# Layer 1's convolution stage with its two branch gates as one Strassen pair, and eight modulation tiles moved to the first merge stage

## The edit

The weight tiles of a layer 1 turn are streamed in another order: attention gate `W[0]`, `w_att_o` `W[1]`, recurrence gate `W[2]`, gate half of `glu` `W[3]`, `w_gla_o` `W[4]`, value half of `glu` `W[5]`. The two branch gates are computed as one Strassen pair: with the 256 tokens split in two halves of 128 (`left`, `right`) and the input channels in even and odd chunks, seven products of 4 matmuls with 128 columns stand in place of two `project`s. VectorE makes four sums of the weight tiles per turn (`late_sums`) and, once in the stage, four sums of the input (`sum_blocks` to `late_t`). ScalarE copies intermediate results out of the accumulating bank (`hold`), VectorE adds the pieces (`late_first`, `late_corner`, `late_gate_cross`).

The loops are shifted: a turn of TensorE's loop closes the pair of turn s, runs the gate half of `glu`, `w_gla_o` and the value half, and then opens the pair of turn s + 1 and runs its `w_att_o`. VectorE's loop makes the sums for turn s + 1 first, then `glu` and the taps of turn s, between which the additions for the pair of turn s + 1 stand at fixed places. After the last turn of the loop `late_end` runs `glu` and the 31 taps of turn 7 alone.

The eight modulation tiles leave the stage: they are computed in `merge1`, at the end of the turns in `MERGE_ADA`, and loaded into the unused context half of `MX`. In `conv_norm` of layer 1 the gates go to other banks.

```diff
+MERGE_ADA = (4, 5, 7, 8, 9, 11, 12, 13)
+ADA_TURNS = {"merge1": (8, 0, 1), "out1": (2, 0, 4), "down1": (4, 0, 5), "attend": (3, 0, 4), "attend_last": (3, 0, 4), "up2": (10, 0, 2),
+             "attend1": (2, 0, 4), "attend1_last": (2, 0, 4)}
...
+        late_t = [SQF[:, i * 512:(i + 1) * 512].rearrange("p (c t) -> p c t", c=KC // 2) for i in range(4)]
+        late_gate, late_gate_held, late_two = work(3072, S), work(1856, 2, P), work(3584, S)
+        near, far = slice(0, P), slice(P, S)
...
+            def conv_halves():
+
+                def product(out, w, b, first=False):
+                    for c in range(KC // 2):
+                        m = pe.matmul(out, w[:, c, :], b[:, c, :], start=first and c == 0, stop=c == KC // 2 - 1,
+                                      skip_group_check=not first)
+                    return m
+
+                def open_pair(s, j, begins=False):
+                    acc, top, cross = (bank[5 - 3 * j + i][:, 0:P] for i in range(3))
+                    a, sums = W[3 * j], conv_w[j]
+                    pe.wait_ge(*s.before(f"acc_taken{j}"))
+                    pe.wait_ge(*s.done(f"loaded{3 * j}"))
+                    if begins:
+                        pe.wait_ge(*s.earlier("state1", 0))
+                    product(acc, a[:, EVEN, :], H[:, EVEN, left], first=True).then_inc(*s.tick(f"p1{j}"))
+                    if begins:
+                        pe.wait_ge(*s.earlier("scored", 0))
+                        pe.wait_ge(*s.before(f"mixed{j}"))
+                        project(s, 3 * j + 1, bank[j][:, 0:S], XS, src=Y2[j], tick=False)
+                        pe.wait_ge(*s.earlier("r_taken", 0))
+                        pe.wait_ge(*s.earlier("head_rstd", 0))
+                    pe.wait_ge(*s.before(f"first_taken{j}"))
+                    product(top, a[:, ODD, :], H[:, ODD, left], first=True).then_inc(*s.tick(f"p2{j}"))
+                    pe.wait_ge(tally.sem("t_summed"), CONV_SUMS + 2)
+                    pe.wait_ge(*s.done(f"p1_held{j}"))
+                    pe.wait_ge(*s.done(f"w_summed{j}", 1))
+                    product(acc, sums[1], late_t[1]).then_inc(*s.tick(f"v2{j}"))
+                    pe.wait_ge(*s.before(f"cross_taken{j}"))
+                    pe.wait_ge(*s.done(f"w_summed{j}", 3))
+                    product(cross, sums[0], late_t[0], first=True).then_inc(*s.tick("unit"))
+                    pe.wait_ge(tally.sem("t_summed"), CONV_SUMS + 3)
+                    pe.wait_ge(*s.done(f"v2_held{j}"))
+                    for c in range(KC // 2):
+                        m = pe.matmul(acc, sums[2][:, c, :], late_t[2][:, c, :], start=False, stop=c == KC // 2 - 1,
+                                      skip_group_check=True)
+                        if begins and c == 0:
+                            m.then_inc(*s.tick("unit"))
+                    m.then_inc(*s.tick(f"v3{j}"))
+
+                def mix(s, j):
+                    pe.wait_ge(*s.before(f"mixed{j}"))
+                    project(s, 3 * j + 1, bank[j][:, 0:S], XS, src=Y2[j])
+
+                def close_pair(s, j):
+                    acc, cross = bank[5 - 3 * j][:, 0:P], bank[7 - 3 * j][:, 0:P]
+                    pe.wait_ge(tally.sem("t_summed"), CONV_SUMS + 4)
+                    pe.wait_ge(*s.done(f"v3_held{j}"))
+                    pe.wait_ge(*s.done(f"loaded{3 * j + 2}"))
+                    product(acc, W[3 * j + 2][:, ODD, :], late_t[3]).then_inc(*s.tick("unit"))
+                    pe.wait_ge(*s.done(f"corner_taken{j}"))
+                    product(cross, conv_w[j][3], H[:, ODD, right]).then_inc(*s.tick(f"c12{j}"))
+
+                def rest(s):
+                    close_pair(s, 0)
+                    pe.wait_ge(*s.before("glu"))
+                    project(s, 3, bank[2][:, 0:S], XS)
+                    mix(s, 1)
+                    project(s, 5, bank[3][:, 0:S], XS)
+
+                def middle(s, following):
+                    rest(s)
+                    open_pair(following, 0)
+                    mix(following, 0)
+
+                return lambda s: open_pair(s, 0, begins=True), middle, rest
...
+            def conv_halves(s):
+
+                def hold(j, made, to):
+                    act.activation(to, bank[5 - 3 * j][:, 0:P], ACT.Copy).then_inc(*s.tick(f"{made}_held{j}"))
+
+                def sigmoid(ap, name, src=None, scale=1.0):
+                    act.activation(ap, ap if src is None else src, ACT.Sigmoid, scale=scale).then_inc(*s.tick(name))
+
+                act.wait_ge(*s.done("p10"))
+                act.wait_ge(*s.before("corner_taken0"))
+                hold(0, "p1", late_gate_held[:, 0, :])
+                act.wait_ge(*s.done("first_taken0"))
+                sigmoid(late_gate[:, near], "gate_sig0")
+                act.wait_ge(*s.done("v20"))
+                act.wait_ge(*s.before("cross_taken0"))
+                hold(0, "v2", late_gate_held[:, 1, :])
+                act.wait_ge(*s.done("v30"))
+                hold(0, "v3", late_gate_held[:, 0, :])
+                act.wait_ge(*s.done("corner_taken0"))
+                sigmoid(late_two[:, far], "gate0", scale=-1.0)
+                act.wait_ge(*s.done("unit", 2))
+                act.wait_ge(*s.before("mixed1"))
+                sigmoid(late_two[:, near], "acc_taken0", src=bank[5][:, 0:P], scale=-1.0)
+                act.wait_ge(*s.done("cross_taken0"))
+                sigmoid(late_gate[:, far], "gate_sig0")
+                act.wait_ge(*s.done("unit", 3))
                 act.wait_ge(*s.before("glu"))
-                act.activation(conv_sg[:, 0:n], bank[1][:, 0:n], ACT.Sigmoid).then_inc(*s.tick("glu_sig"))
-                for b in range(2):
-                    act.wait_ge(*s.done("unit", 2 + 2 * b))
-                    act.wait_ge(*s.before(f"mixed{b}"))
-                    act.activation(sg2[:, b, 0:n], bank[2 + 2 * b][:, 0:n], ACT.Sigmoid).then_inc(*s.tick(f"gate{b}"))
+                sigmoid(conv_sg[:, 0:S], "glu_sig", src=bank[2][:, 0:S])
...
+                    if t in MERGE_ADA:
+                        ada_tile("merge1", MERGE_ADA.index(t), 0)
+                        ada_keep("merge1", MERGE_ADA.index(t))
...
+            def late_sums(f, j):
+                a, sums, made = W[3 * j], conv_w[j], f"w_summed{j}"
+                b = W[3 * j + 2]
+                dve.wait_ge(*f.done(f"loaded{3 * j}"))
+                dve.wait_ge(*f.done(f"loaded{3 * j + 2}"))
+                dve.wait_ge(*f.before(f"c12{j}"))
+                dve.tensor_tensor(sums[0], b[:, EVEN, :], b[:, ODD, :], ALU.add).then_inc(*f.tick(made))
+                dve.wait_ge(*f.done(made, 0))
+                dve.tensor_tensor(sums[1], sums[0], a[:, EVEN, :], ALU.add).then_inc(*f.tick(made))
+                dve.tensor_tensor(sums[2], a[:, EVEN, :], b[:, EVEN, :], ALU.add).then_inc(*f.tick(made))
+                dve.wait_ge(*f.done(made, 1))
+                dve.tensor_tensor(sums[3], sums[1], a[:, ODD, :], ALU.add).then_inc(*f.tick(made))
+
...
+            def late_taps(s, low, high):
...
+            def late_glu(s):
+                dve.wait_ge(*s.done("glu_sig"))
+                dve.wait_ge(*s.done("unit", 5))
+                dve.tensor_tensor(padded[:, 1, PAD:PAD + S], conv_sg[:, 0:S], bank[3][:, 0:S], ALU.mult)\
+                   .then_inc(*s.tick("glu"))
...
+            def late_begin(f):
+                for at in (0, PAD + S):
+                    dve.memset(padded[:, 1, at:at + PAD], 0.0).then_inc(tally.sem("padding"), 1)
+                late_sums(f, 0)
+                sum_blocks(late_t, tally.sem("t_summed"), CONV_SUMS, sides=(left, right))
+                dve.wait_ge(tally.sem("padding"), 4)
+                late_first(f, 0)
+                late_corner(f, 0)
+                late_gate_cross(f)
+                late_mix_att(f)
+                late_mix_gla(f)
+
+            def late_middle(s, f):
+                late_sums(f, 0)
+                late_glu(s)
+                late_taps(s, 0, 4)
+                late_first(f, 0)
+                late_taps(s, 4, 13)
+                late_corner(f, 0)
+                late_taps(s, 13, 20)
+                late_gate_cross(f)
+                late_taps(s, 20, 24)
+                late_mix_att(f)
+                late_taps(s, 24, CONV)
+                late_mix_gla(f)
+
+            def late_end(s):
+                late_glu(s)
+                late_taps(s, 0, CONV)
...
+            pool.wait_ge(tally.sem("ada_done"), 1)
+            load_ada("merge1", 0, ("merge1", "out1"), cond_raw)
...
-            out += tiles if l else [tiles[n] for n in (2, 3, 4, 1, 5, 0)]
+            out += [tiles[n] for n in (2, 3, 4, 1, 5, 0)]
```

More of the change, by code:

```diff
@@ L1688, in gla @@
                 m.then_inc(*s.tick("gla_out"))
-            def conv(s):
-                cols = slice(first_column(s.layer), T2)
-                n = T2 - cols.start
-                pe.wait_ge(*s.before("glu"))
-                for u in range(2):
-                    project(s, u, bank[u][:, 0:n], cols)
```

(45 more changed lines are left out.)

62 lines of the change are left out of this document (30 added, 32 removed).

## The program it belongs to

```python
def _conv_module(glu, p):                       # CONV_WIDTH = 31, 1024 channels
    a, g = jnp.split(glu, 2, axis=-1)
    y = a * jax.nn.sigmoid(g)
    y = lax.conv_general_dilated(y, p['conv_w_dw'], (1,), [(pad, pad)], ...,
                                 feature_group_count=CONV_CH) + p['conv_b_dw']
    y = jax.nn.silu(_layernorm(y, p['conv_ln_g'], p['conv_ln_b']))
    return y @ p['w_conv_o']

def _merge(o_att, o_gla, r, glu, gates, p):
    y_att = o_att @ p['w_att_o']
    y_gla = (_rmsnorm(o_gla, p['gla_norm']) * jax.nn.silu(r)) @ p['w_gla_o']
    y_conv = _conv_module(glu, p)
    g_att, g_gla, g_conv = jnp.split(jax.nn.sigmoid(gates), 3, axis=-1)
    return (g_att * y_att + g_gla * y_gla + g_conv * y_conv) @ p['w_out']
```

## Baseline

| | |
|---|---|
| median of three runs | 3032.93 us |
| profiled execution | 3033.64 us, its span 3031.8 us |
| TensorE busy | 2973.9 us, 98% of the span |
| VectorE busy | 1909.4 us, 63% |
| ScalarE busy | 739.2 us, 24% |
| mean granted clock of TensorE | 0.998 |
| chain that ended last, by engine | TensorE 94%, VectorE 3%, ScalarE 1%, DMA 1%, issue 1% |

### Its profile

One profiled execution on the slowest core, in us unless ns is written; L12 is line 12 of the kernel. 1 busy time (PEld: TensorE's weight loads), 2 busy tenths in 40 slices (PEclk: granted clock), 3 DMA queues, 4 the chain that ended last, 5 costly groups with the idle time before them and its releaser, 6 DMA issues.

```text
span 3031.8 us, 45316 instructions
## 1 busy us (share of the span) xinstructions
PE 2973.9 (98%) x15958; PEld 2451.2 (81%) x15958; DVE 1909.4 (63%) x3765; ACT 739.2 (24%) x1786; POOL 62.8 (2%) x109
## 2 busy tenths in 40 slices
PE   9999999999999999999999999999999999999998
PEld 8888889989985566667775888888866778887998
DVE  4456326667656777768886566665357667863665
ACT  3334212212213333311113041110043431021111
POOL 0000000000010000000000000000000000000000
PEclk9999999999999999999999999999999999999999
DMA  5243334554562311112222114332223123434443
GB/s 194 93 149 111 139 125 168 170 208 163 198 227 104 127 53 50 63 63 83 83 83 89 63 49 146 125 125 90 90 92 119 65 86 129 176 132 153 153 150 115
DMA packets 105049, 363.97 MB, mean 120 GB/s; under 512 B 11488, under 2 KB 17632, under 8 KB 104800
## 3 DMA queue, kind: packets, MB, share of 16 engines
q1 hardware_dynamic: 90832, 310.94, 29.5%
q0 software_dynamic: 14096, 51.39, 4.8%
HBM read 361.23 MB, written 1.05 MB: 119 GB/s over the span
## 4 chain that ended last, share of the span: by engine, by line
PE 94%; DVE 3%; issue 1%; ACT 1%; DMA 1%; DVEq 0%; ACTq 0%; SPq 0%
PE bank L613 25%; PE bank L1126 7%; PE bank L1290 6%; PE bank L1708 5%; PE bank L841 5%; PE bank L1365 4%; PE bank L1592 4%; PE bank L1483 3%; PE bank L624 3%; PE bank L1606 2%; PE bank L1302 2%; PE bank L1456 2%; PE bank L1045 1%; PE bank L1651 1%; PE bank L1168 1%
## 5 line engine op out<-in xcount | busy, mean ns | idle before, releaser
L613 PE MATMUL bank<-H,W 128*128 128x256 f32 (+1 forms) x2048 | 497.3, 400 | 2.9 <-issue 2.8
L613 PEld LDWEIGHTS bank<-H,W 128*128 128x128 f32 x2048 | 386.9, 190 | 99.8 <-issue 52.0
L613 PE MATMUL bank<-YG,W 128*128 128x256 f32 (+1 forms) x912 | 258.9, 439 | 1.3 <-issue 0.8
L613 PEld LDWEIGHTS bank<-YG,W 128*128 128x128 f32 x912 | 172.9, 190 | 74.0 <-issue 56.6
L1483 PE MATMUL bank<-H,W 128*128 128x512 f32 (+1 forms) x320 | 119.4, 509 | 2.5 <-ACT H L2224 2.5
L1592 PE MATMUL bank<-W,H 128*128 128x256 f32 x512 | 118.8, 383 | 0.0
L1592 PEld LDWEIGHTS bank<-W,H 128*128 128x128 f32 x512 | 96.0, 193 | 13.8 <-issue 1.9
L1290 PE MATMUL bank<-MX,SQ 128*128 128x256 f32 x480 | 105.2, 379 | 0.0
L1290 PEld LDWEIGHTS bank<-MX,SQ 128*128 128x128 f32 x480 | 91.2, 190 | 12.4
L1483 PEld LDWEIGHTS bank<-H,W 128*128 128x128 f32 x320 | 58.8, 190 | 45.1 <-issue 38.2
L3655 DVE SCALAR_TENSOR_TENSOR YG<-WORK,PR,YG 128x512 f32 (+1 forms) x120 | 89.7, 747 | 0.0
(11 more groups left out here) (633 smaller groups left out, 5841.8 us busy)
## 6 DMA issues: line engine op xcount, KB each, us to landing
W<-stream SPq DMA_DIRECT2D x556, 512.0 KB, 3.3
WORK<-ada POOLq DMA_DIRECT2D x44, 512.0 KB, 4.5
YG<-ada POOLq DMA_DIRECT2D x40, 512.0 KB, 3.6
W<-stream SPq DMA_DIRECT2D x24, 384.0 KB, 3.7
SQ<-ada POOLq DMA_DIRECT2D x12, 512.0 KB, 7.2
W<-stream SPq DMA_DIRECT2D x16, 128.0 KB, 2.3
CN<-consts SPq DMA_DIRECT2D x1, 1984.0 KB, 15.5
X<-x_in SPq DMA_DIRECT2D x2, 512.0 KB, 5.4
```

The lines of the kernel that those rows point to most:

```text
L613: m = pe.matmul(out_ap, W[u][:, c, :], src[:, c, cols], start=first and c == 0, stop=last and c == k - 1)
```

## A guess before measuring

The prediction took TensorE to bound the stage and what follows. Its terms, -5.3 + 2.2 + 0.5 + 7.1 + 1.6 = +6.1 us, on the median of 3032.93 us gave 3039.0 us, range 3035.0 to 3044.0 us.

## Timing with the edit

New time over old: 1.0024, so close to no change.

The changed kernel takes 3039.70 us (median of 12 runs, 3038.19 to 3041.47), the kernel before on the same chip 3032.16 us (12 runs, 3031.46 to 3033.55). The ratio is 1.0024, with a 95% interval of 1.0015 to 1.0033: slower by 7.5 us. On record were 3039.0 us, 3035.0 to 3044.0. Of all the runs one, of the kernel before beside the last four experiments, took 8589.88 us; it is in no ratio and no median.

The account below looks back on a forecast made before the run.

Parts of the forecast that it names:

- What the change takes from TensorE: Convolution stage: a turn's TensorE work falls from 20.73 to 20.07 us, 5.3 us less over 8 turns.
- The start: Stage's beginning: TensorE waits for VectorE's sums and ScalarE's copies, 2.2 us together, between 1.0 and 3.2.
- The turns: Turns between: ScalarE's copy for the pair may come just late, 0.07 us x 7, 0.5 us, of 0 to 2.1.
- The wait ahead of the mean: Stage's end: last turn's taps run behind the last product, only two gates cover them; TensorE idles 7.1 us (6.8 to 8.0).
- The clock behind the wait: Behind the wait at the stage's end: TensorE's clock falls to the lower level, costing 1.6 us, between 0.8 and 3.2.
- rival 1: Behind the stage-end wait: low clock falls into the wait itself, costs 0.3 us; +4.8, 3037.7 us; chance 0.15.
- The modulation tiles: In `merge1`: the tiles fit VectorE's 3.42 us idle time with 0.15 us to spare, cost nothing; otherwise 1 us.
- Rival 2: Stage's turns: VectorE's chain late by 0.5 us each, 3.5 us in place of 0.5; +9.1, 3042.0 us; chance 0.15.
- Rival 3: Stage's end: other work or slack hides VectorE's 14.4 us tail; -2.6, 3030.3 us, not slower; chance 0.05.

Follow-up runs that it names:

- e1: Kernel before with only the eight modulation tiles moved to `merge1`: 3031.99 us, ratio 0.9999 to the kernel before.
- e4: Changed kernel with 14 matmuls nobody reads (28 instructions) on TensorE ahead of the mean: 3037.05 us, ratio 1.0013 to the kernel before.
- e2: Changed kernel with four gates ahead of the mean in place of two: 3030.74 us, ratio 0.9994 to the kernel before.
- e3: Changed kernel with three gates ahead of the mean in place of two: 3036.05 us, ratio 1.001 to the kernel before.
- e6: Changed kernel with four gates ahead of the mean and `late_first` behind two taps in place of four: 3029.81 us, ratio 0.9989 to the kernel before.
- e7: Changed kernel, four gates ahead of the mean, `late_first` behind two taps, stage-start sums in the order TensorE needs: 3029.37 us, ratio 0.9986 to the kernel before.
- e8: Changed kernel, four gates ahead of the mean, two tile-sized multiplications in each of VectorE's seven loop turns: 3041.42 us, ratio 1.0026 to the kernel before.

## Afterwards

### Why the prediction was right

It was right in its mechanism and, in part by luck, in its sum; point by point:

- **What the change takes from TensorE, -5.3 us.** Right. A turn without a wait is 20.07 us, 0.68 us under the 20.75 us of the earlier trace rows, and short instructions start 0.111 us apart.
- **The start, 2.2 us.** 2.24 us, in the three places that were named; the sums' wait was 1.36 us (1.3 on record), the copies together 0.88 (0.9). The product that waits behind the sigmoid is the fifth itself, not its successor.
- **The turns, 0.5 us.** The place was right, the size too small by half: 0.14 us in six turns, 0.9 us. The copy was put at 7.0 us behind the start of the turn's last 256-column product on `H` (L617 at 2566.79 us), 0.02 us ahead of need, and it ended there: 2573.51 + 0.26 - 2566.79 = 6.98 us. (The loop's turn took 0.29 us in place of 0.2; other terms were shorter.) What the sum left out is the step from the copy's end to TensorE, 0.15 us: L1728 started 2573.92 - 2566.79 = 7.13 us behind it. A margin of 0.02 us out of eight summed durations was no margin.
- **The wait ahead of the mean, 7.1 us.** The mean started 2705.44 - 2691.53 = 13.91 us behind the last product (14.4 on record, though the three terms named there add up to 14.3: the tail is 13.52 us in place of 13.81, the hand-overs 0.39 us in place of 0.5). Less the 7.3 us that it stood behind it before, that is 6.6 us.
- **The clock behind the wait, 1.6 us.** The mis-sized term: 2.57 us. I took over what the clock had lost behind the 3.69 us wait, 3.4 us at the lower level. Here it was low for 6.84 us, twice that; 2.0 us of them fell into the wait itself, as rival 1 had it, and 4.9 us behind it, at a half each 2.4 us. The bounds (0.8 to 3.2 us) held it. This fall is seen in one trace; what the other eleven runs paid there is not shown. The row taken over is, besides, a loss on TensorE alone: behind L1369 a fall of 3.4 us hardly moved what came later, as the last section shows, and that a price from there held within a factor of two here was partly luck. The Trainium skill (TensorE: Matmul & The Clock Gate, What's actually happening) says that the number of matmuls at half rate at a kernel's start changes from run to run. Behind a wait it is the same here: see the falls behind L1369 in the last section.
- **The modulation tiles, 0.** Right: e1 is within 0.1% of before on either side. VectorE has 1.00 us to spare in such a turn, not 0.15. That the tiles' new place shortens the wait at L1369 by 0.5 us was not foreseen.

The terms as measured, -5.3 + 2.2 + 0.9 + 6.6 + 2.6, make +7.0 us, against +6.9 in the pair and +7.5 in the medians. The errors on record (turns and clock 1.4 us too low, wait 0.5 us too high) partly cancelled. The time came within 0.7 us of the forecast also because the median of before was 0.8 us lower in twelve runs than in three: the change itself was 7.5 us, and 6.1 on record. The lower end of the range is under what its own terms give (-5.3 + 1.0 + 0.5 + 7.1 + 0.3 = +3.6, 3036.5 us in place of 3035.0); nothing hangs on it. Rival 2 had its place right and its size nearly four times too large. Rival 3, the hidden tail at 3030.3 us, isn't what the changed kernel does, but it is what it does with two more gates in front of the mean: 3030.74 us. The prediction said that this takes 7 us of other work for TensorE and that the order has only two gates; it didn't say that six more stand right behind the mean and need nothing of it.

### What to carry to other kernels

Where a loop is shifted so that another engine's work of turn s runs beside TensorE's turn s + 1, the last turn's share of that work stands alone behind the loop: compare its length (here 13.9 us) with what TensorE can do meanwhile (6.9 us), and move independent work there before the change is judged. A wait of TensorE may cost more than its length, through the clock behind it; even work that nobody reads, put into the wait, took that part away. Sum a hand-over to the start of the engine that waits, not to the end of the step before it (0.15 us here), and where the margin comes out smaller than the spread of the durations it is summed from, take it as zero and move the step earlier.

### What the runs showed of the hardware

- The granted clock doesn't follow from a wait's length alone. Behind the 6.5 us wait it was low for 6.84 us. Behind a 3.2 us wait at L1369 of the changed kernel (L1366 in e1) it stayed at 1.00 in the traces of e1 and e4, fell for about 3.4 us in those of e2, e3, e6 and e7, and for 6.8 us in those of the changed kernel and e8. The first and the last of the changed kernel's four windows of 2 us with a lower clock (the two between read 0.50):

```profile
2064.00:2066.00 2.00, 0.04 (x1) 0.04 (x1) 1.54 (x6) 0.34 (x1) 0.00 (x0) 0.80 0.99 397
...
2070.00:2072.00 2.00, 2.00 (x6) 1.64 (x5) 2.00 (x2) 0.00 (x0) 0.00 (x0) 0.50 0.00 0
```

- The trace of before has a second fall, of 3.4 us, which the prediction doesn't count: behind a wait of 1.90 us. The other traces have a wait of 1.8 to 1.9 us there and no fall, the changed kernel's among them. In the trace of before:

```profile
2365.37 0.71 PE L1651 MATMUL bank<-SQ 128*128 128x128 f32 x4 [1.90 <-DVE SQ L3554]
```

- What a fall costs in the end depends on what TensorE waits for next. Behind L1369 it starts at 2065.94 us in e4 (clock 1.00) and at 2065.52 us in e6 (low for 3.4 us). The first 44 instructions take 1.69 us longer in e6, yet the 67th starts only 0.17 us later, counted from there, because in e4 TensorE waits 1.35 us for VectorE at that point. The 67th, first in e4, then in e6:

```profile
2081.80 3.72 PE L1369 MATMUL bank<-H,W 128*128 128x256 f32 x16 [1.35 <-DVE MX L3060]
...
2081.55 3.62 PE L1369 MATMUL bank<-H,W 128*128 128x256 f32 x16
```

- 28 junk instructions, which left a wait of 0.43 us, kept the clock at 1.00 from 2698 to 2710 us in the one trace of that kernel.
